# Expert layer with one sorted gather and one combine instead of one of each per expert

### What is the reference?

```python
logits = h.astype(F32) @ router.astype(F32)
top_val, top_idx = lax.top_k(logits, TOP_K)
gates = jax.nn.softmax(top_val, axis=-1)
...
order = jnp.argsort(flat_e)          # assignments, sorted by expert
...
def run_block(args):
    xb, e = args
    return swiglu(xb, w1[e], w3[e], w2[e])   # (silu(h @ w1) * (h @ w3)) @ w2
...
yb = yb * slot_g[:, None].astype(yb.dtype)
return jnp.zeros_like(h).at[slot_tok].add(yb, mode='drop')
```

### Which lines change?

The slots of all experts are laid in one buffer of 1024 columns, sorted by expert. DVE computes from the counts where each expert starts (`startf`) and ends, and each token's two places (`place`). The token rows are split into a high and a low f32r part (`xtok_h` by ACT, `xtok_l` by GpSimd), and one gather in two halves of 512 columns fills `xg`: 128 f32r matmuls. Gate and token number of each slot come from the same one-hot matrix (`slot_gates`). Each expert then loads two numbers, its count and its start, and its matmuls read `xg` at the start as a register offset. Its results are added to `yacc` at the same offset. The trees of gather, rows and scatter are gone, and an expert's code is one group, looped seven times. After the last expert, `combine` transposes all 8 tiles of 128 slots and adds them to the tokens by 128 f32r matmuls; the one-hot matrices for it are made by GpSimd. Five of the last norm's eight matmuls are put between these. The logits are computed with the router as stationary operand, 512 tokens moving, and transposed afterwards.

```diff
--- before.py
+++ after.py
@@ -39,6 +39,7 @@
 
 WIDTHS = (128, 136, 144, 152, 160, 168, 176, 184, 192, 200, 208, 224, 240, 256, 384, 512)
 NARROW = 256
+SLOTS = 2 * T + T
 
 ALU = mybir.AluOpType
 ACT = mybir.ActivationFunctionType
...
         raw_m = sb("raw_m", [P, RAW_M, UW])
+
+        xg = nc.alloc_sbuf_tensor_at("xg", [P, DK, SLOTS], F32, offset=x_at)
+        rsm_t = nc.alloc_sbuf_tensor_at("rsm", [P, 2048], F32, offset=x_at + 4 * DK * SLOTS)
+        G_hi = nc.alloc_sbuf_tensor_at("G_hi", [P, 4, T], F32R, offset=x_at + 4 * DK * SLOTS)
+        yh = nc.alloc_sbuf_tensor_at("yh", [P, 2 * 4, D], F32R, offset=x_at)
+        yl_lo = nc.alloc_sbuf_tensor_at("yl_lo", [P, 4, D], F32R, offset=x_at + 4 * 8 * D)
+        yl_hi = nc.alloc_sbuf_tensor_at("yl_hi", [P, 4, D], F32R, offset=w_at + 4 * 2 * NH * UW)
...
@@ -220,7 +240,7 @@
 
         def sum_bank(n):
 
-            return bank[2][:] if n == 2 else bank[6]
+            return bank[2][:] if n == 2 else bank[0] if n == 4 else bank[6]
 
 
         def units_before(l):
...
@@ -551,20 +584,17 @@
                                (lambda kk: pe.wait_ge(S["mix_ready"], 4 * (l + 1)) if kk < 4 else
                                 pe.wait_ge(S["head_low"], HEADS * l + kk - 3)) if m == 0 else None)
 
-            def expert_group(n, W, e):
-
+            def expert_group(n, W, st):
 
                 for j in range(GJ):
 
                     pe.wait_ge(S["g_cnt"], GJ * n + j - 1)
-                    if j < 2:
-                        pe.wait_ge(S["scatter_added"], DK // 2 * e + j + 1)
                     for w in range(2):
                         i_ = 2 * j + w
                         pe.wait_ge(raw_full[i_], 16 * (loads(1, i_) + n + 1))
                         for kk in range(DK):
-                            i = mm(bank[2 * (j % 2) + w][:, 0:W], raw(i_)[:, kk * P:(kk + 1) * P], xe[:, kk, 0:W],
-                                   start=(kk == 0), stop=(kk == DK - 1))
+                            i = mm(bank[2 * (j % 2) + w][:, 0:W], raw(i_)[:, kk * P:(kk + 1) * P],
+                                   xg[:, kk, bass.ds(st, W)], start=(kk == 0), stop=(kk == DK - 1))
                         i.then_inc(S["used"], 1)
 
                 def share(q_, js):
@@ -576,6 +606,7 @@
                     return i
 
                 pe.wait_ge(S["g_cnt"], GJ * n + GJ - 1)
+                pe.wait_ge(S["slots_ready"], 1)
 
                 for q_, js in ((0, range(GJ - 1)), (1, (0,))):
                     pe.wait_ge(S["y_cnt"], 4 * n + q_ + 1)
...
+            def gather():
+
+                pe.wait_ge(S["xtok_evac"], 8)
+                for half in range(2):
+                    for i4 in range(4):
+                        pe.wait_ge(S["xtok_lo"], 2 * i4 + 2)
+                        pe.wait_ge(S["sel_ready"], 4 * half + i4 + 1)
+                        for m in range(DK):
+                            if half == 1 and i4 == 0:
+                                pe.wait_ge(S["gather_dve" if m % 2 else "gather_act"], m // 2 + 1)
+                            mm(bank[m][:], xtok_h[:, i4, m * P:(m + 1) * P], sel[:, half, i4, :],
+                               start=(i4 == 0), stop=False)
+                            i = mm(bank[m][:], xtok_l[:, i4, m * P:(m + 1) * P], sel[:, half, i4, :],
+                                   start=False, stop=(i4 == 3))
+                            if i4 == 3:
+                                i.then_inc(S["gather"], 1)
+
+            def slot_gates():
+
+                pe.wait_ge(S["gates_split"], 1)
+                for half in range(2):
+                    pe.wait_ge(S["gather_dve" if half else "gather_act"], 4 + 1)
+                    for i4 in range(4):
+                        i = mm(bank[half][:], gz[:, i4, :], sel[:, half, i4, :], start=(i4 == 0), stop=(i4 == 3))
+                i.then_inc(S["gates"], 1)
+                pe.wait_ge(S["gather_act"], 8)
+                pe.wait_ge(S["gather_dve"], 8)
+                pe.wait_ge(S["gates_evac"], 1)
+                for sl in range(8):
+                    i = nc.tensor.transpose(bank[7][:, sl * 32:(sl + 1) * 32], zt[0:32, sl * P:(sl + 1) * P],
+                                            ident[0:32, 0:32])
+                i.then_inc(S["gates_t"], 1)
+
+            def groups(e, W, st):
+                with pe.Fori(0, NG) as gi:
+                    expert_group(e * NG + gi + NG, W, st)
+
+            def combine():
+
+                pe.wait_ge(S["y_cnt"], 4 * NG * (E + 1) + 2)
+
...
-                pe.wait_ge(S["g_cnt"], GJ * NG * (e + 1))
-                pe.wait_ge(S["sel_ready"], e + 1)
-                for m in range(DK):
-                    if m >= 4:
-                        pe.wait_ge(S["gather_evac"], DK * e + m - 3)
-                    for i4 in range(4):
-                        i = mm(bank[m % 4][:, 0:W], xtok[:, i4, m * P:(m + 1) * P], sel[:, i4, 0:W],
-                               start=(i4 == 0), stop=(i4 == 3))
-                    i.then_inc(S["gather"], 1)
-                pe.wait_ge(S["gather_evac"], DK * e + 5)
-                for s in range((W + P - 1) // P):
-                    for i4 in range(4):
-                        i = mm(bank[0][:, s:s + 1], sel[:, i4, s * P:(s + 1) * P], gate9[:, i4, bass.ds(e, 1)],
-                               start=(i4 == 0), stop=(i4 == 3))
-                i.then_inc(S["gates"], 1)
...
-            def groups(e, W):
-                with pe.Fori(0, NG // 2) as gi:
-                    for half in range(2):
-                        expert_group(e * NG + gi * 2 + NG + half, W, e)
-                expert_group(e * NG + 2 * NG - 1, W, e)
-
...
-            def scatter(e, tiles):
-
-                pe.wait_ge(S["G_ready"], e + 1)
...
-                    pe.wait_ge(S["yT_lo"], 8 * e + (2 * tiles - 1 if m2 < 2 else 8))
-                    for m in (2 * m2, 2 * m2 + 1):
-                        for s in range(tiles):
-                            for part in (yh, yl):
-                                i = mm(bank[m], part[:, s, m * P:(m + 1) * P], G[:, s, :],
-                                       start=(s == 0 and part is yh), stop=(s == tiles - 1 and part is yl))
...
+                def to_tokens(m, sl):
+                    mm(bank[m][:], yh[:, sl, m * P:(m + 1) * P], G(sl), start=(sl == 0), stop=False)
+                    return mm(bank[m][:], yl(sl)[:, m * P:(m + 1) * P], G(sl), start=False, stop=(sl == 7))
+
+                slot_rows(0)
+                for sl in range(8):
+                    if sl < 7:
+                        slot_rows(sl + 1)
+                    pe.wait_ge(S["G_ready"], sl + 1)
+                    pe.wait_ge(S["yT_lo"], 2 * sl + 1)
+                    for m in range(4):
+                        i = to_tokens(m, sl)
+                        if sl == 7:
+                            i.then_inc(S["scatter"], 1)
+                pe.wait_ge(S["yT_lo"], 16)
+                for m in range(4, DK):
+                    for sl in range(8):
+                        i = to_tokens(m, sl)
                     i.then_inc(S["scatter"], 1)
+                    if m == 5:
+                        norm_sums(2 * DEPTH, range(0, 3))
+                    if m == 6:
+                        norm_sums(2 * DEPTH, range(3, 5))
+                norm_sums(2 * DEPTH, range(5, DK))
...
@@ -760,27 +813,15 @@
                     with pe.Fori(0, NG) as gi:
                         ffn_group(0, gi, T)
                 else:
-                    pe.wait_ge(S["xn_ready"], 4 * 3 + DK)
                     route()
-                    pe.wait_ge(S["xtok_evac"], 8)
+                    gather()
+                    slot_gates()
+                    pe.wait_ge(S["xg_pad"], 1)
                     pe.wait_ge(S["counts_ready"], 1)
-                    for e in range(E):
-                        spread(e)
-                    pe.wait_ge(S["bc_evac"], E)
-                    pe.wait_ge(S["sel_ready"], 1)
-                    by_count(count_of(0), list(WIDTHS), lambda W: gather(0, W))
-                    pe.wait_ge(S["gates_evac"], 1)
                     with pe.Fori(0, E) as e:
-                        n_tok = count_of(e)
-                        by_count(n_tok, list(WIDTHS), lambda W: groups(e, W))
-                        n_next = count_of(e + 1)
-                        by_count(n_tok, [P, 2 * P, T], lambda W: rows(e, W // P))
-                        with pe.If(n_next >= 0):
-                            by_count(n_next, list(WIDTHS), lambda W: gather(e + 1, W))
-                            pe.nop()
-                        by_count(n_tok, [P, 2 * P, T], lambda W: scatter(e, W // P))
-                    pe.wait_ge(S["scatter_added"], DK // 2 * (E + 1))
-                    norm_sums(2 * DEPTH)
+                        st = start_of(e)
+                        by_count(count_of(e), list(WIDTHS), lambda W: groups(e, W, st))
+                    combine()
...
+            def gather():
+                for half in range(2):
```

(49 more changed lines are left out.)

308 lines of the change are left out of this document (144 added, 164 removed).

### Where does the old version spend its time?

One profiled execution on the slowest core, in us unless ns is written; L12 is line 12 of the kernel. 1 busy time (PEld: TensorE's weight loads), 2 busy tenths in 40 slices (PEclk: granted clock), 3 DMA queues, 4 the chain that ended last, 5 costly groups with the idle time before them and its releaser, 6 DMA issues.

```text
span 3053.4 us, 43393 instructions
## 1 busy us (share of the span) xinstructions
PE 2671.7 (87%) x16732; PEld 2423.9 (79%) x16733; DVE 992.2 (32%) x1450; ACT 606.4 (20%) x873; POOL 246.2 (8%) x109
## 2 busy tenths in 40 slices
PE   7988899999989888797798995996999799697795
PEld 5776688887767767796798894995999699697794
DVE  5767333333367672221211221112111211211213
ACT  3326222222233251111011110111000111111111
POOL 4221301001042211000000000000000000000000
PEclk9879899999988788898899997997999899898897
DMA  4310232222113102384475682781555267386481
GB/s 146 91 56 21 104 96 89 96 95 91 39 57 91 60 17 83 120 295 167 151 253 178 218 292 73 266 268 58 195 195 180 78 228 233 113 296 215 170 293 65
DMA packets 135244, 445.19 MB, mean 146 GB/s; under 512 B 26448, under 2 KB 26448, under 8 KB 134992
## 3 DMA queue, kind: packets, MB, share of 16 engines
q1 hardware_dynamic: 135024, 441.72, 43.0%
HBM read 436.28 MB, written 4.19 MB: 144 GB/s over the span
## 4 chain that ended last, share of the span: by engine, by line
PE 78%; DVE 10%; issue 9%; ACT 2%; POOL 1%; DMA 0%; SPq 0%; DVEq 0%; ACTq 0%; POOLq 0%
PE pair L566 30%; PE pair L574 15%; PE pair L394 5%; PE pair L390 5%; PE pair L391 5%; PE pair L673 2%; PE pair L715 2%; PE pair L624 2%; PE pair L619 1%; PE pair L503 1%; PE pair L620 1%; PE pair L377 1%; PE pair L462 1%; DVE scr L1213 1%; PE pair L438 1%
## 5 line engine op out<-in xcount | busy, mean ns | idle before, releaser
L566 PE MATMUL pair<-xe,raw_m 128*128 128x128 f32 (+4 forms) x5376 | 702.7, 293 | 62.3 <-issue 60.9
L566 PEld LDWEIGHTS pair<-xe,raw_m 128*128 128x128 f32 x5376 | 696.2, 194 | 65.4 <-issue 65.3
L574 PE MATMUL pair<-scr 128*128 128x128 f32 (+4 forms) x3584 | 461.6, 290 | 0.0
L574 PEld LDWEIGHTS pair<-scr 128*128 128x128 f32 x3584 | 456.1, 191 | 0.0
L390 PE MATMUL pair<-xh,wh 128*128 128x512 f32 x960 | 394.3, 411 | 33.7 <-DVE xl L1054 21.7
L391 PE MATMUL pair<-xl,wh 128*128 128x512 f32 x960 | 385.8, 402 | 0.0
L1490 DVE TENSOR_TENSOR scr<-scr,pair 128x256 f32<-128x256 f32 x224 | 94.3, 421 | 819.3 <-PE pair L566 819.3
L390 PEld LDWEIGHTS pair<-xh,wh 128*128 128x128 f32 x960 | 186.5, 194 | 96.6 <-issue 24.4
L1386 DVE TENSOR_TENSOR scr<-scr,pair 128x512 f32<-128x512 f32 x224 | 154.1, 688 | 313.3 <-PE pair L574 313.3
L394 PE MATMUL pair<-xh,wl 128*128 128x512 f32 x960 | 243.3, 397 | 0.0
L566 PE MATMUL pair<-xe,scr 128*128 128x128 f32 (+4 forms) x1792 | 235.4, 290 | 0.0
(11 more groups left out here) (268 smaller groups left out, 2244.0 us busy)
## 6 DMA issues: line engine op xcount, KB each, us to landing
raw_m<-in_we SPq DMA_DIRECT2D x336, 512.0 KB, 4.2
scr<-in_we SPq DMA_DIRECT2D x336, 512.0 KB, 4.3
raw_m<-in_wmix SPq DMA_DIRECT2D x64, 512.0 KB, 4.3
raw_m<-in_wa SPq DMA_DIRECT2D x42, 512.0 KB, 3.5
scr<-in_wa SPq DMA_DIRECT2D x42, 512.0 KB, 3.5
h<-in_x SPq DMA_DIRECT2D x8, 256.0 KB, 4.3
out<-scr SPq DMA_DIRECT2D x8, 256.0 KB, 2.1
u_dram<-scr SPq DMA_DIRECT2D x2, 512.0 KB, 2.8
```

The source lines that it names most:

```text
L566: i = mm(bank[2 * (j % 2) + w][:, 0:W], raw(i_)[:, kk * P:(kk + 1) * P], xe[:, kk, 0:W], start=(kk == 0), stop=(kk == DK - 1))
L574: i = mm(ybank[q_ % 2][:, m, 0:W], raw(2 * GJ + q_)[:, (m * GJ + j) * P:(m * GJ + j + 1) * P], g[:, j, 0:W], start=(j == 0), stop=(j == GJ ...
```

### How long did it take before?

| | us |
|---|---|
| median of 3 runs | 3055.92 |
| span of the profiled execution (first to last instruction) | 3053.4 |
| head of the expert stage, from the norm to expert 0's first matmul | 75.8 |
| the 8 experts' groups | 1374.3 |
| 7 transitions from an expert's last group to the next one's first | 369.2 |
| tail, from the last group to the end | 49.5 |

### Did it help?

New time over old: 0.9396, so faster.

The changed kernel takes 2874.26 us, the median of 4 runs (2870.96 to 2878.40). The kernel before, run on the same chip, takes 3056.7 us (4 runs, 3054.45 to 3062.45). The ratio is 0.9396, with a 95% interval of 0.9383 to 0.9410. The forecast was 2856 us with a range of 2800 to 2905, so the sign and the range held and the time came out 18 us (0.6%) above it. The profiled execution has a span of 2873.6 us, against 3053.4 before: 179.8 us less.

A forecast was written before the change was run, and what follows sets the result against it. TensorE, busy 87% of the span, was taken to bound the kernel, with its gaps at transitions to win. Transitions -228, groups +5, head -4, tail +27 sum to -200: span 2853.4, median 2856 us, range 2800 to 2905.

The forecast's parts named there:

- The transitions: Seven changes between experts: 369.2 us would fall to 141, a gain of 228, bounds 193 and 287.
- the sum of 141: Seven transitions after the change: exits of 90 us plus entries of 51 us, or 20 each.
- I let these cancel: Transitions: scatter's cover of entries (3.6 to 7.2 us each) and a second number load, against exits including the `rows` tree.
- my upper bound of 176 us: The seven transitions' total if the scatter had covered 5 us of each entry before.
- The price per jump: Tree of widths: each jump to far code costs some 4 to 5.5 us.
- The groups: Experts' matmul groups: 1374.3 us unchanged, plus 5 us for two entries that now come after a pause.
- rival 2: Register offset costs time in every record of L566, say 0.01 us: +72, so 2928 us; chance 0.09.
- rival 3: One-group loop fetches its code anew each turn: 48 turns at 5.8 us, +278, so 3134 us; chance 0.04.
- Rival 1: Shorter code makes jumps cheaper; at half price exits and entries fall from 141 to about 75: 2790 us; chance 0.12.
- Rival 4: No gain, because the transitions were hidden anyway; no chance of its own given.
- The head: Stretch before expert 0, whose start moves from 1260.4 to 1256.1: gain 4 us, bounds -8 (loss) and +8.
- The tail: Stretch after the last expert, with the combine now bare: 76.3 us against 49.5, +27, bounds +20 and +37.

The follow-up runs named there:

- the skewed tree: Changed kernel with the tree of widths asking for 128 first, the other 15 widths in a tree of four levels behind it: 2798.93 us, ratio 0.9141.
- the four widths: Changed kernel with widths 128, 152, 200 and 512 in place of 16: 2747.63 us, ratio 0.8990.
- one-width kernel: Changed kernel with every expert computing 200 columns, so without the tree of widths: 3143.97 us, one run.
- the kernel with three copies: Changed kernel with each width's code as three groups again, a loop over two and a third behind it: 2880.52 us, ratio 0.9408.

### Why was the prediction right, and where it was off?

**What bounds it: right.** The changed kernel is still TensorE plus its gaps, and "issue" is the only releaser in the gaps that matter.

**The transitions: the mechanism right, the term too large by 22 us.** They fell by 205.6 us, not 228; the bounds were 193 and 287. Transition by transition (forecast in the words of the prediction's last part):

| to expert | 1 | 2 | 3 | 4 | 5 | 6 | 7 |
|---|---|---|---|---|---|---|---|
| forecast | 30 | 10 to 12 | 30 | 25 | 18 to 20 | 10 to 12 | 18 to 20 |
| measured | 32.3 | 15.6 | 29.8 | 24.1 | 21.3 | 15.4 | 25.2 |

The order follows the tree's shape and is right but for expert 7: its gap was forecast level with that ahead of 5 and below that ahead of 4, and came out above both. That is a slip against the prediction's own rows: the way out of width 128 is 18.9 us in the windows' terms and the way in without a jump 3.6, so 22.5, where it said 18 to 20 (and 18.9 + 7.9 = 26.8 ahead of expert 3, where it said 30). The slip is in the signs, not in the sum of 141. The weak step of the sum is "I let these cancel". Of the 22 us, 6 are the second number load, which I had named and not priced. The other 16 or so I put down to the entries before, which the scatter's matmuls covered for a part, 3.6 to 7.2 us each by my own estimate. No run shows that share by itself, so its size is argued and not shown. With 16 / 7 = 2.3 us per entry it stays below that estimate. The trace of before speaks for it: ahead of expert 1 two code packets start at 1461.8 and 1462.0 us, while scatter's matmuls run until 1464.5, and in all seven transitions packets start 2.1 to 3.2 us before scatter's last matmul ends. So the fetches of the way in had begun under cover.

By the Trainium skill, Advanced Engine Details and Errata, section Engine Queue Depths, TensorE's queue holds 64 instructions, and by that the transitions should have been near my upper bound of 176 us. They were 163.6, and about 158 without the second load, between my 141 and that bound; no run here shows the queue's depth. A page's rule that speaks for cover was worth more weight than "they cancel".

**The price per jump: right for the sum, wrong as a rule.** I read 4 to 5.5 us per jump off the tree, and for this tree it gave the sum of the gaps within 22 us and nearly their order. But the skewed tree and the four widths show that a jump into code still in memory costs under 1.5 us (0.90 and 0.70 with no packet). What I had priced is a fetch: pairs of packets some 5 us apart, 2.4 to 2.9 us per packet over a gap. With 16 copies in the balanced tree there are about two packets to a jump (12 for six jumps ahead of expert 1), and the two readings agree; with four they differ by 90 us (2830 against 2740 as expected, 2747.63 measured). The packets of the earlier trace rows were the better measure, and I used them only to name the cause.

**The groups: right.** +5 forecast, +4.0 measured. Later blocks of 128 records at W = 128 take 14.29 us. The earlier trace rows has only first blocks; the second of expert 2 in the kernel before, from the chain of waits, took as long:

```profile
1717.64 14.29 PE pair L566 x128
```

So the register offset is free, and rival 2 falls. The warm-up after a gap is there: the first blocks of experts 2 and 6, 14.55 us each before, take 16.28 and 17.38, together 4.6 us more where I had added 5.

**The one-group loop: rival 3 refuted.** Between 1660 and 1780 us, inside expert 2, the code queue moved nothing, and in 1259 to 1405 one packet. The Trainium skill, Runtime: NRT & Kernel Launch, section Instruction fetch mechanics, has a two-line window by which a group's 384 records might not stay in memory. The 56 turns of the one-width kernel without a gap (1818.71 of 1822.00 us busy) contradict a refetch at each turn. So does the kernel with three copies: in its expert 2 no packet moves from 1680.2 to 1778.5 us, over two turns of a loop of 768 records. That section's stall on a taken branch to code outside what is in memory agrees with the packets in every gap above 3 us. The larger memory that the same section gives TensorE agrees with copies that stay.

**Rival 1, shorter jumps: refuted** by the three copies (163.4 against 163.6 us). Rival 4, that the transitions were hidden anyway, falls with the 205.6 us gained in them.

**The head: a gain of 4 us forecast, a loss of 3.8 measured.** The logits were near the forecast: 9.17 us for the 16 records, not 8.6, from 1191.37, ended 10 us behind the start of the first `xe` where I had 9.3. What I missed is DVE's eight comparisons beside GpSimd, 9.4 us in place of 1.2. I had priced the ranking "as before, 3.6", with GpSimd named only in the bounds. Without the collision the way from the start of `xe` to expert 0 is 63.1 us against my 60.4 (1195.7 to 1256.1), so the rest of the arithmetic was 2.7 us short, with 0.6 of it in the logits; I didn't follow the other 2.1.

**The tail: +27 forecast, +23.1 measured.** The exit is 16.7 us and the last stretch 10.8, as forecast. Between them 45.2 us in place of 48.6. The timeline of TensorE, answering to the earlier trace rows:

```profile
2817.66 3.30 PE L740 MATMUL pair<-con,scr 128*128 128x128 f32 x16 [16.80 <-issue]
2820.72 0.48 PE L745 MATMUL pair<-G_lo,yh 128*128 128x512 f32 x1
2821.03 0.40 PE L746 MATMUL pair<-G_lo,yl_lo 128*128 128x512 f32 x1
...
2822.68 1.03 PE L740 MATMUL pair<-con,scr 128*128 128x128 f32 x8
2823.47 0.47 PE L745 MATMUL pair<-G_lo,yh 128*128 128x512 f32 x1
```

The first matmul of the combine stands 3.1 us behind the first transposes, not 4.2: ACT and DVE copy the first tile while the second's transposes run. In the first half eight matmuls and eight transposes then take 2.75 us a step (2822.68 to 2825.43), with no wait for ACT or DVE. Two more terms were too large. The first 16 transposes hold eight of the 56 that I had priced apart, 1.0 us. And the slow start of 1.7 us had been paid in them: the granted clock is 0.58 in the window 2817.6 to 2821.0 and 1.00 from 2821.0 to 2850.0. With the 1.1 us above they make 3.8, about the 3.4 that are missing.

### What carries over to other kernels?

Where a wait is called "issue" and the code queue moves packets in it, count the packets and ask which copies of code are live: here 2.4 to 2.9 us each in the changed kernel's gaps, and none for code already there. A tree of specialised copies pays for each copy in fetches; with 6 of 16 widths this kernel's ratio went from 0.9396 to 0.8937, and with GpSimd moved as well to 0.8926. And a step moved to GpSimd must be placed away from DVE's steps on the path: its comparisons of two operands were slowed, and so was a comparison with a scalar (1.67 to 4.70 us).

### What did the runs show of the hardware that was not expected?

- TensorE keeps several copies of a group's code: with four widths, entries to a copy used before cost at most 1.4 us and no packet, but for one of 3.62 us with one packet. With five or six, some moved packets again. How much it holds, and which copy it drops, stays open.
- A missed jump mostly moves two packets of code at nearly the same time, and pairs follow each other some 5 us apart.
- The distance of a jump doesn't matter: 163.4 and 163.6 us of gaps with code three times as long between the copies.
- A loop's turn of 192 matmuls and their weight loads costs nothing on TensorE, nor does the jump back to the head of the outer loop in the kernel with one width.
- A number load from SBUF on TensorE costs nothing that can be seen where the matmuls run without a gap (one width), and 0.86 us in an open gap.
- A DVE operation on two operands of 128x64 went from 0.22 to 1.30 us beside GpSimd's subtractions of 128x512; a copy of 128x32 from PSUM in the same stretch took 0.19 with and without. Four comparisons of 128x512 with a scalar went from 1.67 to 4.70 us, and GpSimd's own eight subtractions from 9.84 to 12.46 where they met these.
